# Barriers of the prompt stages, window moves, early blocks and gathered rows in a decoder layer kernel

**Profile.** One profiled execution on the slowest core, in us unless ns is written; L12 is line 12 of the kernel. 1 busy time (PEld: TensorE's weight loads), 2 busy tenths in 40 slices (PEclk: granted clock), 3 DMA queues, 4 the chain that ended last, 5 costly groups with the idle time before them and its releaser, 6 DMA issues.

```text
span 2484.1 us, 37894 instructions
## 1 busy us (share of the span) xinstructions
PE 2298.1 (93%) x12921; PEld 1896.2 (76%) x12921; DVE 1548.5 (62%) x3167; ACT 940.5 (38%) x1432; POOL 390.8 (16%) x370
## 2 busy tenths in 40 slices
PE   7997887999999788998999879999999999999996
PEld 7996674666666436985577779999999999999995
DVE  3342331344434423769898877777777777777777
ACT  3224643445444401223356623333333333333332
POOL 0001000000000000000000043333333333333330
PEclk9998888989989888999999989999999999999998
DMA  4226985766666574303355699999999999999982
GB/s 129 87 88 204 304 270 186 233 194 208 209 212 215 171 255 143 97 25 97 99 197 183 235 344 322 314 314 313 313 315 313 311 312 311 314 313 312 311 294 82
DMA packets 224063, 568.20 MB, mean 229 GB/s; under 512 B 18017, under 2 KB 96418, under 8 KB 221282
## 3 DMA queue, kind: packets, MB, share of 16 engines
q1 hardware_dynamic: 174946, 327.75, 39.9%
q0 software_dynamic: 49024, 239.23, 27.7%
HBM read 528.24 MB, written 105.12 MB: 255 GB/s over the span
## 4 chain that ended last, share of the span: by engine, by line
PE 71%; DVE 6%; DMA 4%; SPq 2%; ACT 2%; issue 2%; DVEq 0%; ACTq 0%
PE psum L2067 21%; PE psum L2055 16%; PE psum L1842 6%; PE psum L1563 3%; PE psum L2045 3%; PE psum L999 3%; PE psum L1865 3%; PE psum L1071 2%; PE psum L1053 2%; PE psum L989 2%; PE psum L1419 2%; PE psum L1021 2%; DMA sample<-in_cache_v_sb_dram 1%; DMA peer<-in_ln_b_dram 1%; DMA peer<-in_peer_wq_dram 1%
## 5 line engine op out<-in xcount | busy, mean ns | idle before, releaser
L2067 PE MATMUL psum<-expert_parts 128*128 128x512 f32 x2304 | 550.5, 395 | 0.0
L2067 PEld LDWEIGHTS psum<-expert_parts 128*128 128x128 f32 x2304 | 427.0, 189 | 86.3 <-issue 0.8
L2055 PE MATMUL psum<-h_parts,expert_parts 128*128 128x384 f32 x2304 | 444.2, 341 | 2.9 <-DVE expert_parts L2172 1.5
L2055 PEld LDWEIGHTS psum<-h_parts,expert_parts 128*128 128x128 f32 x2304 | 402.9, 189 | 10.9 <-issue 1.8
L2119 ACT ACTIVATE expert_parts<-peer 128x1024 fp32r<-128x1024 f32 x128 | 135.8, 1061 | 359.1 <-PE psum L2067 322.2
L2172 DVE TENSOR_TENSOR expert_parts<-psum,expert_parts 128x512 fp32r<-128x512 f32 x192 | 132.7, 691 | 151.4 <-ACT expert_parts L2113 151.4
L2215 DVE SCALAR_TENSOR_TENSOR kept<-experts,kept 128x1024 f32<-128x1024 f32 x160 | 205.0, 1281 | 5.3 <-DVE kept L2205 3.0
L2030 POOL DMA_INDIRECT experts<-in_peer_v_dram,kept x160 | 188.5, 1178 | 70.1 <-issue 47.5
L1842 PE MATMUL psum<-h_whole,gate_table 128*128 128x384 f32 x512 | 179.0, 493 | 13.8 <-ACT gate_table L1894 13.8
L1326 DVE TENSOR_TENSOR sample_parts<-sample,sample_parts 128x512 fp32r<-128x512 f32 x128 | 85.1, 690 | 157.5 <-ACT sample_parts L1179 157.0
L400 PE MATMUL psum<-projection_parts 128*128 128x256 f32 (+1 forms) x1440 | 173.5, 282 | 3.8 <-DVE projection_parts L506 3.8
(11 more groups left out here) (281 smaller groups left out, 3261.9 us busy)
## 6 DMA issues: line engine op xcount, KB each, us to landing
peer<-in_peer_v_dram SPq DMA_DIRECT2D x128, 512.0 KB, 5.2
peer<-in_peer_u_dram SPq DMA_DIRECT2D x96, 512.0 KB, 5.4
sample<-in_cache_k_sb_dram SPq DMA_DIRECT2D x128, 256.0 KB, 3.1
sample<-in_cache_v_sb_dram SPq DMA_DIRECT2D x128, 256.0 KB, 2.9
out_dram<-in_state_k_win_dram POOLq DMA_DIRECT2D x8, 4088.0 KB, 35.6
out_dram<-in_state_v_win_dram POOLq DMA_DIRECT2D x8, 4088.0 KB, 33.8
gates_dram<-gate_table SPq DMA_DIRECT2D x12, 2048.0 KB, 7.1
experts<-gates_dram SPq DMA_DIRECT2D x32, 768.0 KB, 6.9
```

What stands on the lines that cost most here:

```text
L2055: last = pe.matmul(bank(6)[:, 0:ND], lhsT=u_t[s][:, a, k, :], rhs=h1_r[:, b, k, 0:ND], start=(k == 0 and n == 0), stop=(k == KD - 1 and n ...
L2067: last = pe.matmul(bank(2 * t + half), lhsT=weight[s][:, a, t * P:(t + 1) * P], rhs=v_r[s][:, b, half * 512:(half + 1) * 512], start=(firs ...
```

**Old kernel.**

| what | value |
|---|---|
| time, median of 3 runs | 2494.16 us (2484.43 to 2496.2) |
| time of the profiled execution | 2485.89 us |
| its span | 2484.1 us |
| mean granted TensorE clock | 0.954 |
| TensorE matmuls busy | 2298.1 us, 93% |
| VectorE busy | 1548.5 us, 62% |
| ScalarE busy | 940.5 us, 38% |
| GpSimd busy | 390.8 us, 16% |
| TensorE in the chain that ended last | 71% |
| moved by DMA between 248 and 310 us, with seven window moves under way | 304 GB/s |
| a window move, issue to landing, median | 33.8 and 35.6 us |
| first projection matmul | at 20.89 us |

**Task.**

```python
p = h @ w_in                                   # q, k, v of two kinds of heads
o_sb, o_dil = ...                              # attention of the two kinds
h1 = layer_norm(alpha * x + concat(o_sb, o_dil) @ w_out)

def peer_ffn(x, wq, subkeys, u_tab, v_tab):    # per token
    q = (x @ wq).reshape(n, PEER_HEADS, 2, PEER_DKEY // 2)
    s = jnp.einsum('nhcd,ckd->nhck', q, subkeys)
    ...                                        # top 16 of the sums of two top 16s: eid, g
    hpre = jnp.einsum('nd,nhkd->nhk', x, u_tab[eid])
    a = jax.nn.gelu(hpre) * g
    return jnp.einsum('nhk,nhkd->nd', a, v_tab[eid])

y = layer_norm(alpha * h1 + peer_ffn(h1))
kc = jnp.concatenate([state_k_win, kd_s], axis=1)   # out: kc[:, n_buf + T - keep_s:]
```

**Change tried.** The first barrier leaves GpSimd out. The second barrier, between the two kinds of prompt attention, is gone, and waits on single semaphores stand in its place. At the start, the square of constants is loaded first and the prompt's rows in four loads with a semaphore each. The window moves are spread over their four places as 11, 0, 0, 5 in place of 7, 4, 3, 2. The early blocks 29, 30 and 31 are computed behind the last chunk of the gate table in place of beside chunks 8, 9 and 10. In the expert loop, the dots of the gathered rows of the first groups are shared out in another way: those of group 1 come mostly within group 1, and the steady order begins with group 2.

```diff
--- before.py
+++ after.py
@@ -247,14 +247,17 @@
 
 
         over = sem("stage_over")
+        WITHOUT_POOL = (1,)
         stage = {}
 
         def end_stage(eng):
 
             name = eng.engine
             stage[name] = stage.get(name, 0) + 1
+            if eng is nc.gpsimd and stage[name] in WITHOUT_POOL:
+                return
             eng.drain().then_inc(over, 1)
-            eng.wait_ge(over, 5 * stage[name])
+            eng.wait_ge(over, 5 * stage[name] - len([n for n in WITHOUT_POOL if n <= stage[name]]))
 
         def clear_semaphores(sp):
 
@@ -298,6 +301,7 @@
         xs_rows = x_sample.rearrange("b t d -> (b t) d")
         w_in_g = w_in.rearrange("(e k p) (g c) -> g e p k c", e=2, p=P, c=WC)
         NG_IN = 2 * len(GROUPS)
+        X_IN = ("x_prompt_in", "x_in_1", "x_in_2", "x_in_3", "small_in")
 
         def rows_of(t):
             return P if t < NT - 1 else NS
@@ -310,10 +314,11 @@
 
         @part("sp")
         def _(sp):
-            sp.dma_start(x_nat[:, 0:4, :], x_rows).then_inc(sem("x_prompt_in"), 16)
+            sp.dma_start(sq, square).then_inc(sem("square_in"), 16)
+            for t in range(4):
+                sp.dma_start(x_nat[:, t, :], x_rows[:, t, :]).then_inc(sem(X_IN[t]), 16)
             sp.wait_ge(sem("tail_cleared"), 1)
             sp.dma_start(x_nat[0:NS, 4, :], xs_rows).then_inc(sem("small_in"), 16)
-            sp.dma_start(sq, square).then_inc(sem("square_in"), 16)
             sp.dma_start(cos_sb, cosine).then_inc(sem("angles_in"), 16)
             sp.dma_start(sin_sb, sine).then_inc(sem("angles_in"), 16)
             sp.dma_start(pages_sb[:, :], page_table.rearrange("b j -> (b j)").rearrange("(o n) -> o n", o=1))\
@@ -354,7 +359,7 @@
         def _(pe):
             pe.wait_ge(sem("square_in"), 16)
             for t in range(NT):
-                pe.wait_ge(sem("x_prompt_in" if t < 4 else "small_in"), 16)
+                pe.wait_ge(sem(X_IN[t]), 16)
                 r = rows_of(t)
                 for half in range(2):
                     u = 2 * t + half
@@ -556,7 +561,7 @@
         bias = small[:, 0:8]
         bias_ht = small[:, 8:40].rearrange("p (h t) -> p h t", h=H)
 
-        MOVES = (7, 4, 3, 2)
+        MOVES = (11, 0, 0, 5)
 
         def move_state(pool, turn):
             for n in range(sum(MOVES[:turn]), sum(MOVES[:turn + 1])):
@@ -686,10 +691,6 @@
                 if h + 1 < H:
                     softplus(h + 1)
 
-        for engine in programs:
-            programs[engine].append(end_stage)
-
-
         PT_AT = (0, 1, 3, 6)
         dl_p = [take(WIDE, WORK)] + [take(WIDE)]
         dl_t = [take(WIDE) for _ in range(2)]
@@ -706,6 +707,9 @@
             def scores(h):
                 if h >= 1:
                     pe.wait_ge(sem("dl_logits"), 4 * h)
+                else:
+                    pe.wait_ge(sem("sb_logits"), H)
+                    pe.wait_ge(sem("sb_exponents"), H)
                 for qb in range(KB):
                     last = pe.matmul(bank(qb)[:, 0:(qb + 1) * P], lhsT=q_z["dil"][:, h, qb * P:(qb + 1) * P],
                                      rhs=k_t["dil"][:, h // 2, 0:(qb + 1) * P], start=True, stop=True)
@@ -730,6 +734,8 @@
                 pe.wait_ge(sem("dl_exp"), 4 * h + 4)
                 if h >= 1:
                     pe.wait_ge(sem("dl_turned"), h)
+                else:
+                    pe.wait_ge(sem("sb_out_copied"), H)
                 for j in range(10):
                     last = pe.transpose(bank(4, 3)[:, j * P:(j + 1) * P], dl_p[h % 2][:, j * P:(j + 1) * P], ident)
                 last.then_inc(sem("dl_turn"), 1)
@@ -765,6 +771,8 @@
                 dve.wait_ge(sem("dl_scores"), h + 1)
                 if h >= 2:
                     dve.wait_ge(sem("dl_turn"), h - 1)
+                else:
+                    dve.wait_ge(sem("sb_out"), H - 1 + h)
                 for qb in range(KB):
                     a, w = PT_AT[qb] * P, (qb + 1) * P
                     dve.tensor_tensor_reduce(out=dl_p[h % 2][:, a:a + w], in0=bank(qb)[:, 0:w], in1=counts[:, qb, 0:w],
@@ -809,6 +817,7 @@
 
         @part("act")
         def _(act):
+            act.wait_ge(sem("k_dil_out"), (1 + DB) * 16)
             for u in range(8):
                 t, half = u // 2, u % 2
                 act.wait_ge(sem("o_t_ready"), u + 1)
@@ -1699,7 +1708,8 @@
         QUARTER = CHUNK // 4
         early_u = [y.rearrange("p (k d) -> p k d", k=KD) for y in (y_t, y_s)]
         EXP_AFTER = {1: 0, 5: 1, 10: 2, 15: 3, 22: 4}
-        BLOCK_OF = {1: 17, 2: 18, 3: 19, 4: 25, 5: 26, 6: 27, 7: 28, 8: 29, 9: 30, 10: 31}
+        BLOCK_OF = {1: 17, 2: 18, 3: 19, 4: 25, 5: 26, 6: 27, 7: 28}
+        BLOCKS_LAST = range(29, SETS)
         FIRST_OF = ((0, 12), (12, 17), (20, 25))
 
         def gate_schedule(turn, block, chunk):
@@ -1712,6 +1722,8 @@
                 if t >= 1:
                     for c in range(TILE_CHUNKS * (t - 1), TILE_CHUNKS * t):
                         chunk(c, BLOCK_OF.get(c))
+            for e in BLOCKS_LAST:
+                block(e)
         wq_era.close()
         place[0] = KEPT + PEER
         take_in(wq_era, "gate_table", 4 * NK * CHUNK + 4 * D)
@@ -1952,6 +1964,10 @@
         weight = [take_r(2 * ND).rearrange("p (s n) -> p s n", s=2) for _ in range(2)]
         gelu_e = [take(ND) for _ in range(2)]
         FULL = 2 * (SET - 1)
+
+        AHEAD_FIRST = ((), (), (), (0,))
+        AHEAD_SECOND = ((), (0,), (1,), (2, 3, 4))
+        AHEAD = ((0,), (1, 2), (3,), (4,))
 
         def is_full(k):
             return k % SET != SET - 1
@@ -2148,9 +2164,9 @@
                         if not is_last(turn, k):
                             u_high(f + 1, 1 - j % 2, 1)
                     weight_high(x, s, gelu[j % 2] if is_full(k) else gelu_e[k // SET])
-                    if isinstance(turn, int) and turn == 0 and k < SET:
-                        if k == 1:
-                            rows_gelu(0)
+                    if isinstance(turn, int) and turn == 0:
+                        if k % SET == 1:
+                            rows_gelu(k // SET)
                     elif k % SET == 0:
                         rows_gelu(2 * turn + k // SET)
 
@@ -2231,12 +2247,13 @@
                     x = 2 * SET * turn + k
                     s, q, r = k % 2, 2 * turn + k // SET, k % SET
                     first = isinstance(turn, int) and turn == 0 and k < SET
+                    second = isinstance(turn, int) and turn == 0 and k >= SET
                     final = isinstance(turn, int) and turn == SETS // 2 - 1 and k >= SET
                     full = is_full(k) and not is_last(turn, k)
                     f, e = FULL * turn + full_of(k), full_of(k) % 2
                     if full:
                         u_low(f + 1, 1 - e, 0)
-                    if r in (1, 2) and not first:
+                    if r in (1, 2) and not first and not second:
                         add(q, r + 1)
                     gate(x, turn, k)
                     if full:
@@ -2244,19 +2261,22 @@
                     weight_low(x, s, k)
                     v_low(x, s)
                     if first:
-                        for p in ((0, 1, 2), (3, 4), (), ())[r]:
+                        for p in ((0, 1), (2, 3, 4), (), ())[r]:
                             dot(0, p)
-                    if r == (2 if first else 0):
+                    if second and r == 0:
+                        for p in (1, 2, 3, 4):
+                            dot(1, p)
+                    if r == (2 if first else 1 if second else 0):
                         rows_gate(q)
                         add(q, 0)
                         add(q, 1)
-                    if first and r == 3:
+                    if (first and r == 3) or (second and r == 2):
                         add(q, 2)
                         add(q, 3)
                     if r == (2 if final else 3):
                         add(q, 4)
                     if not final:
-                        for p in ((), (), (0, 1), (2, 3, 4))[r] if first else ((0,), (1, 2), (3,), (4,))[r]:
+                        for p in (AHEAD_FIRST if first else AHEAD_SECOND if second else AHEAD)[r]:
                             dot(q + 1, p)
 
             over_turns(dve, blocks)
```

**After the run.** The kernel now needs 1.3% more time.

The changed kernel takes 2523.4 us (median of 4 runs, 2520.71 to 2528.22), the kernel before 2495.18 us in the same runs. The ratio is 1.0129 with a 95% interval of 1.0105 to 1.0152: slower by 28 us of the medians. The profiled execution took 2523.18 us with a span of 2521.4 us. The forecast of 2512 us, range 2472 to 2532, had the sign and about two thirds of the size.

A forecast was written before the change was run, and what follows sets the result against it. The prediction took TensorE to bound almost the whole kernel, so its idle times count. Its terms, -15 - 3 - 7 + 38 + 12 - 6, summed to +19 us, giving 2512 us, range 2472 to 2532.

The forecast's parts named there:

- the sign: Whole kernel: slower, with chance 0.58, against 0.22 for faster by over 0.5% and 0.2 for within it.
- five window moves in the stage of the peer queries: Peer queries: five moves in place of two delay the weights that the third group's query matmuls need, about +38 us.
- -7 us in the output projection: Output projection: three moves leave, so the late norm rows and TensorE's 7.28 us wait for VectorE go, about -7 us.
- The early blocks: Gate table: moving three blocks frees some 1.5 us, adds about 19 at its end, fills some 6 idle: +12 us net.
- The gathered rows: Expert loop: later dots take away most of the 6.15 us stall and its slow matmuls, about -6 us.
- The first loads: Kernel start: the square and the first prompt rows land earlier, about -3 us.
- The barriers: Prompt stages: nearly all of TensorE's idle 8.35 us at the first barrier and 7.70 us at the second goes, about -15 us.

The follow-up runs named there:

- The whole prompt part alone: Kernel before with the first barrier without GpSimd, the second gone, the new first loads and window moves as 11, 0, 3, 2: 2477.88 us, ratio 0.9928.

**Why the forecast had the sign but fell 11 us short.**

The forecast was a sum of six terms, 19 us in all, with 2512 us as the time; measured were 2523.4 us. (On the 2494.16 us known then, 19 us more are 2513, so 1 us was lost in the adding up.) The kernel became slower mainly because the weights of the peer queries were stuck behind five window moves, which put the third group's matmuls 38.1 us later. That was in the forecast, and two of its gains were not there.

**The main cause: five window moves in the stage of the peer queries hold back the weights of the third group.** Forecast +38 us there and -7 us in the output projection, which loses its three moves. In the timelines the third group's first matmul comes 75.4 us behind the stage's first in place of 37.3 us: +38.1 us. The output projection became 10.0 us shorter, as the norm's rows landed 5.2 us after their issue in place of 30.3. Two runs bound the cause from both sides: three of the five moves put back take 24 us off the changed kernel (2499.85 us), and the new spread of the moves alone adds 24 us to the kernel before (2518.64 beside 2494.35 us). The forecast's reason, that the load's small pieces get little beside a move, held: in the changed kernel, from 952 to 1010 us, the queue of the weights moved 356 packets of 1 KB while that of the moves moved 354, most of them of 65 KB, one for one; the other 1724 packets went between 1010 and 1018 us, when the moves were through, and the load landed 65.9 us after its issue. The Trainium skill has a rule on this in DMA: Bandwidth & Descriptors, section Queues, rings and completion order: each DMA engine serves the queues it has work for in turn, one packet at a time. By that rule, the trace agrees: five moves were 400 packets, 25 for each of 16 engines, and a load of 1 MB some 1024 small ones, 64 for each, so that in turns the load still has packets left when the pile ends. What the forecast left out is that the loss hangs on the piling up. With the same five moves issued one at a time the third group's weights landed after 14.6 us, TensorE did not wait for them, and the kernel took 2476.89 us. Beside a running move the load got as little there (16 packets beside 48); it went in the 6.8 us in which one move ended and the next began (1814 packets).

**The early blocks: forecast +12 us, in the timelines +15 us.** The forecast put 19 us of blocks at the end of the gate table against some 6 us of filled gap and 1.5 us of a faster table. From the first early block to the loop's first transposes the way grew by 21.9 us, and the gap behind gave 6.8 us back. The faster table did not show (its last matmuls ended 310.4 us behind the first early block, 309.4 before): without matmuls of blocks between them, TensorE waits 2.46 us for VectorE in each half chunk and its granted clock falls (0.91 from 1404 to 1441 us, before it was 1.00 from 1381 to 1417; the last table matmuls took 5.47 us, not 3.84), and the first moved block waits 1.94 us for a gelu that ScalarE now does only behind the last table copy. With the blocks back the kernel took 2509.48 us, 14 us less than the changed one. The term was mis-sized by 3 us.

**The gathered rows: forecast -6 us, and nothing came.** This is the step that failed. The forecast took most of a 6.15 us stall in the loop's second group as gained. That stall is gone, but it was not a wait for rows: VectorE was busy without a pause from 1468.42 to 1475.96 us with three `add`s and three `dot`s in a row, ahead of the low part (`u_low`) that TensorE waited for. VectorE's timeline of the kernel before, where L2215 is `add`, L2199 `dot` and L2172 `u_low`:

```profile
1468.42 4.11 DVE L2215 SCALAR_TENSOR_TENSOR kept<-experts,kept 128x1024 f32<-128x1024 f32 x3
1472.44 1.22 DVE L2199 SCALAR_TENSOR_TENSOR experts<-experts,kept 128x1024 f32<-128x1024 f32 x1
...
1475.88 0.69 DVE L2172 TENSOR_TENSOR expert_parts<-psum,expert_parts 128x512 fp32r<-128x512 f32 x1
```

The new order has as much work for VectorE (73.2 us busy in the stretch from the loop's first hidden matmuls to a steady group, 73.3 before) and only puts it elsewhere. Now TensorE waits 3.64 us behind an `add` and a `dot`, the `add` having waited 2.29 us for a gathered row, and 1.97 us behind an `add` and three `dot`s. With the old order back, the stretch took 95.6 us; in all four kernels with the old order it took 95.4 to 95.9 us, and in four with the new order 93.8 to 98.1 us.

**The first loads: forecast -3 us, in the timelines +0.7 us.** The prompt's rows did land earlier: the first transposes ran at 5.20 us in place of 10.14. But their low parts are VectorE's, and VectorE clears buffers until 13 us in both kernels; the third tile's transposes waited for it, at 13.76 us. The changed kernel's timeline shows it:

```profile
5.20 1.94 PE L369 MATMUL psum<-kept 128*128 128x128 f32 x8 [5.20 <-DMA kept<-in_x_prompt_dram]
...
11.20 1.87 DVE L473 MEMSET prompt<- 64x2176 f32 x1 [0.51 <-issue]
12.99 3.21 DVE L517 TENSOR_TENSOR projection_parts<-psum,projection_parts 128x512 fp32r<-128x512 f32 x5
13.76 4.01 PE L369 MATMUL psum<-kept 128*128 128x128 f32 x24 [4.28 <-DVE projection_parts L517]
```

**The barriers: forecast -15 us, in the timelines -11.6 us.** The idle times of 8.35 and 7.70 us shrank to 0.50 and to nothing. Some came back: the second scores wait longer for the counts, and the dilated attention runs at a granted clock of 0.87 in place of 0.91 and takes 2.3 us more. The whole prompt part alone made the kernel 16.5 us faster, with an interval of 11 to 25.

The parts do not add up to better than some 10 us, as the runs of one kernel spread by up to 19 us (those of the kernel before by 17) and the attention over the sampled tokens, which nothing here touches, took 495 to 501 us in the traces. The main cause is outside that doubt: its two runs and three traces agree.

**What to carry to other kernels.**

Before moving a large background transfer to another stage, list the loads of that stage which the bounding engine needs soon after its start, and count how many transfers would be queued ahead of them. Issue such transfers one by one, each behind the landing of the last, so that the loads get the gaps between them: here that turned a loss of 28 us into a gain of 15 us. Work that fills a gap pays only up to the gap's length: 21 us of blocks for 7 us of idle time lose. And where an engine waits for VectorE, look first whether VectorE is itself waiting or only busy: here another order of the same work moved such a stall without making the stretch shorter.

**What the runs showed of the hardware.**

- A 1 MB load of 1 KB pieces landed 65.9 us after its issue behind five queued moves of 4088 KB, 27.7 us behind two, 14.6 us behind a single one, and 5.3 us where it was issued some 1 us before the running move landed. While moves were queued, the two queues took turns: 354 packets of the moves and 356 of the load in 58 us. In the output projection before, the norm's first rows were issued 0.3 us ahead of the first of three moves and landed after 4.2 us; the second, issued 0.1 us behind that move, after 30.3 us.
- The wait of 35 us also cost clock. In the changed kernel the granted clock was 0.99 between 955 and 980 us, with TensorE busy throughout, 0.58 over the 38 us around the stall, in which TensorE was busy 3.5 us, and 0.72 in the 22 us behind it, as this view of those stretches shows (us, busy time of each engine with its instructions, clock, DMA share, GB/s). The third group's first 24 matmuls took 6.97 us where a later 24 took 4.41.

```profile
955.00:980.00 25.00, 25.00 (x171) 24.34 (x170) 0.00 (x0) 1.75 (x4) 0.00 (x0) 0.99 1.05 342
980.00:1018.00 38.00, 3.50 (x28) 3.30 (x26) 0.17 (x1) 2.60 (x3) 0.00 (x0) 0.58 0.90 299
1018.00:1040.00 22.00, 17.66 (x91) 16.66 (x92) 21.73 (x120) 5.46 (x10) 0.00 (x0) 0.72 0.24 75
```

- The second barrier of the kernel before fell at 310.9 us, 94 us after the first of seven moves was issued, at some 13.4 us a move about when the last landed. It may be that GpSimd's drain waits for its own transfers, but the row names the queue of SyncE as what came last there; no run tested it.
